# Scale tiles as stationary panels, key/value weights by feature block, two shift tiles on TensorE

## Chip, cores, metric

One Trainium2 chip, one launch on all 8 NeuronCores. Each core computes 132 of the 1056 new frames and reads its weights itself; nothing passes between cores. The time is device microseconds of the slowest core.

## What is computed

One layer of a streaming encoder: two RMS norms, each modulated by a conditioning vector, latent attention and a short convolution, a gated feed-forward. The part that matters here:

```python
mod = jax.nn.silu(c) @ w_ada + b_ada          # 1024 -> 6 x 1024, for prompt and sample
sh1, sc1, g1, sh2, sc2, g2 = jnp.split(mod[:, None, :], 6, axis=-1)
h = rms_norm(x, norm_mix_g) * (1 + sc1) + sh1
proj = h @ w_in                                # query, key/value latent, rotary key, convolution
...
latent = rms_norm(c_kv, kv_norm_g)
k_rope_new = apply_rope(k_r[:, :, None, :], pos)[:, :, 0, :]
```

Every core needs the latents and rotary keys of all 1024 frames ("slots"), but queries and the rest of `proj` for its own 132 frames and two neighbours alone.

## The kernel before

Features lie on the 128 partitions in 8 blocks (KD), tokens along the free axis. x is given as XK, 8 blocks of 128x1024 slots. `w_ada` makes 48 tiles of 128 outputs, 512 KB each: 8 of scale 1 ("gain"), 8 of shift 1, and 32 more.

**Front stage.** (1) The 8 gain tiles run on TensorE (`first_gain`, L512): the two conditioning columns CS are stationary, the weights move, 2 x 512 columns a tile. Four tiles fill rows of a bank, ScalarE copies them (L888), TensorE turns them into columns (L524), VectorE adds bias and gain (L1181, L1169), so A1 comes in two halves of 4 blocks. (2) For each block k, ScalarE scales the slots' 892 other columns by A1 and rounds them (`slot_hi`, L904), VectorE takes the rest (`slot_lo`, L1192), and `kv_product(k)` (L563 to L565) adds hi x hi, hi x lo and lo x hi for three 128-wide key/value panels and two halves of 446 slots: 18 matmuls a block, 144 in all, into 6 banks. The panels' own rounding and rest are `weight_hi` (L909) and `weight_lo` (L1205), 512 KB a panel. (3) Squares of the slots (L895, L1200) are summed by L585 (stationary 128x128, two moving columns of ones), become a norm by a square root (L935) and a reciprocal (L1239), are spread over the partitions by L544 and copied to RSLOT (L939). (4) The own tokens: VectorE scales them by the norm into HO (L1246), ScalarE applies gain and shift (L947), TensorE multiplies by the three panels (L628, 48 records in two halves; the second needs shift tiles 4 to 7). (5) All other `w_ada` tiles run on VectorE as multiply and sum over the conditioning COND, spread over the partitions (`half_ada`, L1149), two passes a tile; the 8 shift tiles come first. The input panels (L534) follow L628.

**Order.** Every engine's list is written out by hand. SyncE issues all loads in the order of `load_order` (L101) into a ring of 12 panels RAW; panel g waits until panel g - 12 has been used. Key/value weights and slots are slipped in by WEIGHTS_AFTER and SLOTS_AFTER, the conditioning as a load spread over 128 partitions (1 MB written) ahead of slot 2. The slots' hi/lo pairs have a ring of three. A matmul on float32 shows as two records, one on rounded float32 as one.

## Time and profile before

| | us |
|---|---|
| runs: median (lowest to highest of 3) | 361.44 (360.24 to 362.97) |
| the profiled execution | 360.86 |
| its span, slowest core (core 1) | 359.1 |
| spans of the 8 cores | 356.4 to 359.1 |
| TensorE, VectorE, ScalarE busy of the span | 315.0, 199.1, 126.6 |

The span is from the first to the last instruction. A row of a timeline gives start, duration, engine, line, operation, tiles and count, and in brackets the idle time ahead of it and what ended that. [...]

### The profile page before, as it was taken

The page shows a single profiled execution, that of the slowest core. Times are in us where ns is not written, and L with a number is a line of the kernel's source. Part 1 is how long each engine was busy: PE and PEld are TensorE (multiplying, and loading weights), DVE is VectorE, ACT ScalarE, POOL GpSimd, SP SyncE. Part 2 cuts the span into 40 slices and gives each one's busy share as a digit, 9 for nine tenths or more (in the row PEclk, how much of TensorE's full clock was granted, in tenths as well). Part 3 has the DMA queues.
Part 4 walks back from the last instruction along what each step waited for, and adds up shares of the span by engine and source line. Part 5 has one row for each costly group of instructions (what it writes and reads, how often), then busy time and mean ns, then how long its engine had stood idle before and what let it go on. Part 6 is the DMA issues. An engine that isn't in the chain of part 4 may idle for free.

```text
span 359.1 us, 6708 instructions; the slowest of 8 cores (356.4 to 359.1 us)
## 1 busy us (share of the span) xinstructions
PE 315.0 (88%) x2320; PEld 287.4 (80%) x2320; DVE 199.1 (55%) x371; ACT 126.6 (35%) x258; POOL 39.7 (11%) x27
## 2 busy tenths in 40 slices
PE   1887988969989999978886886999999999999991
PEld 0156477869979988867886886889999999999990
DVE  0165577967988597884888859283453330011013
ACT  1174362438320477284768521750000000000002
POOL 0000000000010000031587800000000000011010
PEclk9998998989999999995999999999999999999998
DMA  7999999845679974994022238998999999999501
GB/s 178 323 308 340 342 296 379 262 117 152 201 211 298 306 257 141 292 305 186 15 105 78 100 117 266 292 319 260 315 338 334 349 292 329 348 338 346 179 0 61
DMA packets 24704, 86.83 MB, mean 242 GB/s; under 512 B 2904, under 2 KB 3480, under 8 KB 24544
## 3 DMA queue, kind: packets, MB, share of 16 engines
q1 hardware_dynamic: 24672, 86.41, 74.5%
q8 instruction: 19, 0.31, 0.4%
q14 instruction: 13, 0.11, 0.2%
HBM read 85.70 MB, written 0.70 MB: 241 GB/s over the span
## 4 chain that ended last, share of the span: by engine, by line
PE 54%; DVE 20%; issue 13%; DMA 5%; ACT 4%; SPq 2%; DVEq 1%; ACTq 0%
PE PS L534 25%; PE PS L848 11%; DMA XK<-x_slots 5%; DVE MP L1413 4%; DVE PROD L1149 2%; DVE EARLY_JUNK L1149 2%; PE PS L749 2%; DVE RC L1435 2%; PE PS L512 1%; DVE JUNK L1149 1%; PE PS L628 1%; PE PS L716 1%; PE PS L674 1%; PE PS L675 1%; ACT XA L1096 1%
## 5 line engine op out<-in xcount | busy, mean ns | idle before, releaser
L534 PE MATMUL PS<-H,RAW 128*128 128x132 f32 x640 | 72.7, 276 | 0.5 <-ACT H L1113 0.3
L534 PEld LDWEIGHTS PS<-H,RAW 128*128 128x128 f32 x640 | 72.2, 190 | 1.0 <-issue 1.0
L1532 POOL TENSOR_TENSOR PROD<-RAW,COND 128x1024 f32<-128x1024 f32 x14 | 32.8, 2366 | 74.3 <-DVE PROD L1149 58.5
L848 PE MATMUL PS<-AB,RAW 128*128 128x132 f32 x352 | 40.6, 276 | 0.0
L848 PEld LDWEIGHTS PS<-AB,RAW 128*128 128x128 f32 x352 | 40.1, 190 | 0.0
L534 PE MATMUL PS<-HO,RAW 128*128 128x134 f32 (+1 forms) x288 | 34.6, 278 | 2.2 <-DVE CT L1336 1.6
L534 PEld LDWEIGHTS PS<-HO,RAW 128*128 128x128 f32 x288 | 33.5, 189 | 2.8 <-issue 2.8
L1149 DVE SCALAR_TENSOR_TENSOR PROD<-RAW,COND 128x1024 f32<-128x1024 f32 x26 | 31.8, 1225 | 2.1
L1505 DVE TENSOR_TENSOR AB<-PS,SL 128x132 f32<-128x132 f32 x20 | 5.9, 296 | 44.8 <-PE PS L534 44.8
L1149 DVE SCALAR_TENSOR_TENSOR JUNK<-RAW,COND 128x1024 f32<-128x1024 f32 x24 | 29.3, 1221 | 1.5 <-DVE MOD L1164 0.2
L1119 ACT ACTIVATE SL<-PS 128x132 f32<-128x132 f32 x20 | 5.6, 280 | 63.6 <-PE PS L534 63.6
L1453 DVE SCALAR_TENSOR_TENSOR XN<-PS,MOD,X 128x32 f32<-128x32 f32 (+1 forms) x16 | 3.8, 281 | 36.9 <-PE PS L848 36.9
L563 PE MATMUL PS<-XH,HI 128*128 128x446 f32 x48 | 19.6, 408 | 4.4 <-DVE XH L1192 3.9
L512 PE MATMUL PS<-RAW,CS 128*2 128x512 f32 x32 | 15.8, 645 | 7.9 <-DMA RAW<-w_ada 7.9
L1536 POOL TENSOR_SCALAR H<-XN,VEC 128x132 f32<-128x132 f32 x8 | 4.9, 613 | 139.8 <-DVE XN L1453 139.8
L1149 DVE SCALAR_TENSOR_TENSOR EARLY_JUNK<-RAW,COND 128x1024 f32<-128x1024 f32 x16 | 19.5, 1221 | 0.7
L716 PE MATMUL PS<-QT,KT 100*128 100x132 f32 x128 | 19.3, 301 | 0.2 <-ACT SS L1062 0.2
L564 PE MATMUL PS<-XH,HI 128*128 128x446 f32 x48 | 18.6, 387 | 0.0
L565 PE MATMUL PS<-XH,KVL 128*128 128x446 f32 x48 | 18.6, 387 | 0.0
L716 PEld LDWEIGHTS PS<-QT,KT 100*128 100x128 f32 x128 | 17.7, 211 | 0.5 <-issue 0.3
L512 PEld LDWEIGHTS PS<-RAW,CS 128*2 128x2 f32 x32 | 2.6, 88 | 18.6 <-issue 18.5
L749 PE MATMUL PS<-SS,VV 128*128 128x132 f32 x128 | 17.1, 290 | 0.0
(163 smaller groups left out, 487.4 us busy)
## 6 DMA issues: line engine op xcount, KB each, us to landing
RAW<-w_ada SPq DMA_DIRECT2D x48, 512.0 KB, 9.5
RAW<-w_gu SPq DMA_DIRECT2D x44, 512.0 KB, 10.7
RAW<-w_down SPq DMA_DIRECT2D x22, 512.0 KB, 13.9
RAW<-w_in SPq DMA_DIRECT2D x18, 512.0 KB, 5.4
XK<-x_slots SPq DMA_DIRECT2D x8, 512.0 KB, 19.5
RAW<-w_out SPq DMA_DIRECT2D x8, 512.0 KB, 4.0
RAW<-w_uq SPq DMA_DIRECT2D x8, 384.0 KB, 5.1
RAWK<-w_in SPq DMA_DIRECT2D x3, 512.0 KB, 12.7
```

The costliest lines, as they stand in the source:

```text
L512: mm = pe.matmul(PS[0:2, ROW_BANK, :], CS[:, k, :], RAW[g % NRAW][:, i * HS:(i + 1) * HS], start=k == 0, stop=k == KD - 1)
L534: mm = pe.matmul(dst, RAW[raw_of(s)][:, k * P:(k + 1) * P], t, start=k == 0, stop=k == len(tokens) - 1)
L563: pe.matmul(dst, HI[i][:, c], XH[k % RING][:, 0, xs], start=k == 0, stop=False)
L564: pe.matmul(dst, HI[i][:, c], XH[k % RING][:, 1, xs], start=False, stop=False)
L565: mm = pe.matmul(dst, KVL[i][:, c], XH[k % RING][:, 0, xs], start=False, stop=k == KD - 1)
L716: mm = pe.matmul(PS[:, 3 + t // 3, (t % 3) * W:(t % 3 + 1) * W], KT[0:QC, h, t * P:(t + 1) * P], QT[0:QC, h, :], start=True, stop=True)
L749: mm = pe.matmul(PS[:, VALUE_BANKS[h % 2], 0:W], VV[:, t, h // 2, VH * (h % 2):VH * (h % 2) + 2 * VH], SS[h % 3][:, t, :], start=t == 0, s ...
L848: mm = pe.matmul(PS[:, m % TILES, 0:W], RAW[raw_of(s)][:, b % 8 * P:(b % 8 + 1) * P], AB[:, k, :], start=k == 0, stop=k == NF - 1)
L1149: dve.scalar_tensor_tensor(junk_of(n)[:], RAW[g % NRAW][:], 1.0, COND[:, st, :], ALU.mult, ALU.mult, accum_out=MOD[:, tile_of(n), st:st + ...
L1413: dve.tensor_reduce(MP[:, h % 2, :], SS[h % 3][:].rearrange("p t q -> p q t"), AX_X, ALU.max).then_inc(max_part, 1)
L1435: dve.reciprocal(RC[own, h // 2 % 2, :], PS[other, bank, 0:W]).then_inc(rc_ready, 1)
L1532: pool.tensor_tensor(PROD[st][:], RAW[g % NRAW][:], COND[:, st, :], ALU.mult).then_inc(ada_product, 1)
```

## The change

- **Gain tiles** are stored as 128x128 panels and become stationary, the two columns of CS move (`modulate`): 8 products a tile, result 128x2 in a bank. ScalarE makes A1 of block k directly (`keep_gain`, with B1 = (bias + 1) x norm weight). The turning by TensorE, the row copies and VectorE's `first_gain` go. A1 comes block by block; tile k+1 runs ahead of `kv_product(k)`.
- **Key/value weights** are one array RAWK by feature block, loaded and rounded in pieces of blocks 0, 1, 2 to 3, 4 to 7. The first piece is 192 KB.
- **Loads**: gain 0, piece 0, slot 0, piece 1, gain 1, slot 1 and so on. Slots 0 and 1 are scaled in two halves.
- **Two shift tiles** (0 and 1) run on TensorE like gain tiles; VectorE has six early tiles in place of eight.
- **Conditioning**: 8 KB in one partition, spread by four matmuls with a row of ones (`spread_cond`, banks 3, 4, 5, 7), Silu straight from the banks (`keep_cond`).
- **Order**: square sums and shift 1 stand between the halves of block 6, the spreading of the norms between the halves of block 7. RSLOT is copied in three parts, HO scaled in two. VectorE's CKV of the first bank stands behind two passes of `ada`.

```diff
-ADA_FIRST, ADA_PANELS, ADA_VALUES, ADA_UQ, ADA_HEADS, ADA_OUT, ADA_LAST = KD, 3, 6, 4, HEADS - 1, 4, KD
+ADA_FIRST, ADA_PANELS, ADA_VALUES, ADA_UQ, ADA_HEADS, ADA_OUT, ADA_LAST = 6, 3, 6, 4, HEADS - 1, 4, KD
-N_ADA = 5 * KD
+N_ADA = 6 * KD - KD - 2
+PE_SHIFTS = 2
-GAIN_ROWS = 4
+SUM_COLUMN = 2 * KD
+WEIGHT_PIECES = ((0, 1), (1, 2), (2, 4), (4, KD))
+HALVED = 2
@@ -100,9 +103,9 @@
 def load_order():
...
+    front = "g0 g1 g2 a0 g3 g4 a1 g5 a2 s0 g6 g7 a3 s1 a4 a5"
+    order = [({"g": "gain", "s": "shift", "a": "ada"}[e[0]], int(e[1])) for e in front.split()]
+    ada = iter(range(ADA_FIRST, N_ADA))
@@ -126,8 +129,9 @@
-WEIGHTS_AFTER = {("gain", 3): (0,), ("gain", 4): (1, 2)}
-SLOTS_AFTER = {("gain", 3): (0,), ("gain", 4): (1, 2), ("gain", 7): (3,), ("ada", 1): (4, 5), ("ada", 2): (6, 7)}
+WEIGHTS_FIRST = {("gain", 0): (0,), ("gain", 2): (2,), ("gain", 4): (3,)}
+SLOTS_AFTER = {("gain", n): (n,) for n in range(KD)}
+WEIGHTS_LAST = {("gain", 0): (1,)}
 def after_gate(i):
@@ -141,6 +145,9 @@
+PE_TILES = [("gain", n) for n in range(KD - 2)] + [("shift", 0), ("gain", KD - 2), ("gain", KD - 1), ("shift", 1)]
 def width(s):
@@ -451,18 +470,27 @@
         def _(sp):
+            sp.dma_start(ROW[:].rearrange("p (s d) -> p s d", s=2), d_cond[None]).then_inc(row_loaded, 16)
...
+            src.update({("shift", n): d_ada[KD + n] for n in range(PE_SHIFTS)})
+            src.update({("ada", n): d_ada[KD + PE_SHIFTS + n] for n in range(N_ADA)})
+            def weights(what, table):
+                for i in table.get(what, ()):
+                    a, b = WEIGHT_PIECES[i]
+                    sp.dma_start(RAWK[:, a:b], d_kv[:, a:b]).then_inc(kvw_loaded[i], 16)
@@ -474,14 +502,12 @@
...
+                weights((kind, n), WEIGHTS_FIRST)
+                for k in SLOTS_AFTER.get((kind, n), ()):
+                    sp.dma_start(XK[:, k], d_x[:, k]).then_inc(x_loaded[k], 16)
+                weights((kind, n), WEIGHTS_LAST)
+                if (kind, n) == ("shift", 1):
                     sp.dma_start(IDENT[:], d_ident).then_inc(ident_loaded, 16)
...
+            def modulate(what):
+                g = PLACE[what]
+                i = PE_TILES.index(what)
...
+                if i == 0:
+                    pe.wait_ge(c_ready, 1)
+                elif what[0] == "gain":
+                    pe.wait_ge(gain_ready, what[1])
+                else:
+                    pe.wait_ge(cond_ready, 4)
+                dst = PS[:, *sum_place(what)]
+                for k in range(KD):
+                    mm = pe.matmul(dst, RAW[g % NRAW][:, k * P:(k + 1) * P], CS[:, k, :], start=k == 0, stop=k == KD - 1)
...
+            def spread_cond(n):
+                if n == 0:
+                    pe.wait_ge(row_loaded, 16)
+                pe.matmul(PS[:, COND_BANKS[n], :], ONES[0:1, :], ROW[0:1, n * HS:(n + 1) * HS], start=True, stop=True)\
+                    .then_inc(cond_spread, 1)
             def product(dst, s, tokens, normed=False):
@@ -536,58 +562,62 @@
             pe.wait_ge(consts_set, 2)
-            pe.wait_ge(c_ready, 1)
...
+            def spread_norms(tiles):
+                for t in tiles:
+                    dst = PS[:, NORM_BANK[t // 4], (t % 4) * P:(t % 4 + 1) * P]
...
-            turn_group(0)
...
+            spread_cond(0)
+            spread_cond(1)
+            modulate(("gain", 0))
+            spread_cond(2)
+            spread_cond(3)
+            def kv_product(k, h):
+                piece = sum(k >= a for a, _ in WEIGHT_PIECES)
+                pe.wait_ge(w_lo, piece)
+                pe.wait_ge(x_lo, 2 * k + h + 1 if k < HALVED else k + HALVED + 1)
+                if k == 0 and h == 1:
+                    pe.wait_ge(cond_ready, 3)
+                xs = slice(h * HN, (h + 1) * HN)
+                for i in range(N_KV):
...
+                    whi = HIK[:, k, i, :]
+                    wlo = KVL[:, k, i, :] if i < 2 else KVL2[:, k, :]
+                    pe.matmul(dst, whi, XH[k % RING][:, 0, xs], start=k == 0, stop=False)
+                    pe.matmul(dst, whi, XH[k % RING][:, 1, xs], start=False, stop=False)
+                    mm = pe.matmul(dst, wlo, XH[k % RING][:, 0, xs], start=False, stop=k == KD - 1)
...
+                if k < KD - 1 and h:
-            first_gain(4)
             for k in range(KD):
...
-                    kv_product(k, (0,))
-                    turn_group(1)
-                    kv_product(k, (1,))
...
-                    kv_product(k)
                 if k == KD - 3:
+                    modulate(("shift", 0))
+                if 0 < k < KD - 1:
+                    modulate(("gain", k + 1))
+                kv_product(k, 0)
+                if k == 0:
+                    modulate(("gain", 1))
+                if k == KD - 2:
...
+                    pe.wait_ge(gain_ready, KD)
                     mm.then_inc(slot_sum, 1)
...
+                    modulate(("shift", 1))
+                if k == KD - 1:
+                    pe.wait_ge(ident_loaded, 16)
                     pe.wait_ge(slot_rstd, 1)
-                    spread_norms(0)
-                    spread_norms(1)
+                    pe.wait_ge(mod_kept, 1)
+                    spread_norms(range(4))
+                    spread_norms(range(4, 8))
+                kv_product(k, 1)
             def latent_sums():
@@ -883,9 +913,19 @@
...
+            def keep_cond(n):
+                act.wait_ge(cond_spread, n + 1)
+                act.activation(COND[:].rearrange("p s d -> p (s d)")[:, n * HS:(n + 1) * HS], PS[:, COND_BANKS[n], :], ACT.Silu)\
+                    .then_inc(cond_ready, 1)
+            def keep_gain(k):
+                i = PE_TILES.index(("gain", k))
+                act.wait_ge(ada_done, i + 1)
+                act.wait_ge(base_ready, 1)
+                act.activation(A1[:, k, :], PS[:, *sum_place(("gain", k))], ACT.Identity, scale=vec(V_NMIX + 2 * k), bias=B1[:, 2 * k:2 * k + 1])\
+                    .then_inc(gain_ready, 1)
             def square_slots(k):
@@ -897,52 +937,62 @@
             def slot_hi(k):
...
+                act.wait_ge(gain_ready, k + 1)
...
+                for a, b in ((0, HN), (HN, NO)) if k < HALVED else ((0, NO),):
...
+            def weight_hi(n):
+                a, b = WEIGHT_PIECES[n]
+                act.wait_ge(kvw_loaded[n], 16)
+                act.activation(HIK[:, a:b], RAWK[:, a:b], ACT.Copy).then_inc(w_hi, 1)
+            keep_cond(0)
+            keep_cond(1)
             weight_hi(0)
-            keep_row(0)
+            keep_gain(0)
             slot_hi(0)
+            keep_cond(2)
+            keep_cond(3)
             weight_hi(1)
-            weight_hi(2)
+            keep_gain(1)
             slot_hi(1)
             square_slots(0)
             square_slots(1)
-            act.wait_ge(cond_loaded, 16)
...
+            weight_hi(2)
+            keep_gain(2)
             slot_hi(2)
             square_slots(2)
+            keep_gain(3)
             slot_hi(3)
+            weight_hi(3)
             square_slots(3)
+            keep_gain(4)
+            slot_hi(4)
             square_slots(4)
-            keep_row(1)
-            slot_hi(4)
+            keep_gain(5)
+            slot_hi(5)
             square_slots(5)
-            slot_hi(5)
+            keep_gain(6)
+            slot_hi(6)
             square_slots(6)
-            slot_hi(6)
             square_slots(7)
+            keep_gain(7)
+            slot_hi(7)
             act.wait_ge(consts_set, 2)
             act.wait_ge(slot_sum, 1)
-            slot_hi(7)
...
+            for n, (a, b) in enumerate(((0, WH), (WH, HS), (HS, NS))):
+                act.wait_ge(slot_spread, b // NS + 1)
+                act.activation(RSLOT[:, a:b], PS[:, NORM_BANK[a // HS], a % HS:a % HS + b - a], ACT.Copy).then_inc(rslot_kept, 1)
-            act.wait_ge(h_step, 1)
             for k in range(KD):
...
+                    act.wait_ge(h_step, k // HALF_KD + 1)
+                    act.wait_ge(mod_kept, 2 + k // HALF_KD)
...
             def slot_lo(k):
...
+                dve.wait_ge(gain_ready, k + 1)
+                for n, (a, b) in enumerate(((0, HN), (HN, NO)) if k < HALVED else ((0, NO),)):
+                    dve.wait_ge(x_hi, 2 * k + n + 1 if k < HALVED else k + HALVED + 1)
@@ -1199,54 +1241,69 @@
...
+            def weight_lo(n):
+                k = slice(*WEIGHT_PIECES[n])
+                dve.wait_ge(w_hi, n + 1)
+                dve.tensor_tensor(KVL[:, k], RAWK[:, k, 0:2], HIK[:, k, 0:2].bitcast(F32), ALU.subtract)
+                dve.tensor_tensor(KVL2[:, k], RAWK[:, k, 2], HIK[:, k, 2].bitcast(F32), ALU.subtract).then_inc(w_lo, 1)
+            def pe_shifts():
+                dve.wait_ge(ada_done, len(PE_TILES))
+                for n in range(PE_SHIFTS):
+                    ins = dve.tensor_tensor(MOD[:, SH1 + n, :], PS[:, *sum_place(("shift", n))], vec(V_BADA + 2 * (SH1 + n), 2), ALU.add)
+                ins.then_inc(mod_kept, 1)
             def shift_ready(part):
...
+                add_bias(SH1 + (part * HALF_KD or PE_SHIFTS), SH1 + k.stop, 2 + part)
+            def scale_own(part):
+                k = slice(HALF_KD * part, HALF_KD * (part + 1))
+                dve.tensor_tensor(HO[:, k, 0:WH], XK[:, k, 0:WH], RSLOT[:, 0:WH].unsqueeze(1).broadcast_to([P, HALF_KD, WH]), ALU.mult)\
+                    .then_inc(h_step, 1)
             weight_lo(0)
-            first_gain(0)
             slot_lo(0)
             weight_lo(1)
-            weight_lo(2)
             slot_lo(1)
             add_squares(1)
+            weight_lo(2)
             slot_lo(2)
+            add_squares(2)
             ada()
-            add_squares(2)
             slot_lo(3)
             add_squares(3)
-            half_ada()
+            weight_lo(3)
+            slot_lo(4)
+            ada()
+            slot_lo(5)
             add_squares(4)
-            first_gain(1)
-            slot_lo(4)
             half_ada()
             add_squares(5)
-            slot_lo(5)
+            slot_lo(6)
             half_ada()
             add_squares(6)
-            slot_lo(6)
+            add_squares(7)
+            slot_lo(7)
             half_ada()
-            add_squares(7)
-            ada()
+            pe_shifts()
             dve.wait_ge(slot_dev, 1)
             dve.reciprocal(RT[:], RT[:]).then_inc(slot_rstd, 1)
+            half_ada()
+            dve.wait_ge(mod_kept, 1)
+            shift_ready(0)
+            dve.wait_ge(rslot_kept, 1)
+            scale_own(0)
+            scale_own(1)
             ada()
-            slot_lo(7)
-            ada()
-            shift_ready(0)
...
-            dve.wait_ge(rslot_kept, 2)
...
+            dve.wait_ge(rslot_kept, 3)
             dve.wait_ge(kv_full, 1)
             dve.tensor_tensor(CKV[:, 0, PIECES[0]], PS[:, 0, 0:HN], RSLOT[:, PIECES[0]], ALU.mult).then_inc(ckv_kept, 1)
-            ada()
             ada()
             shift_ready(1)
```

## Rows read from the trace of the kernel before

**Rows 1.** The spans of the cores: us from first to last instruction, mean granted clock.

```profile
core 1: 359.1 us, clock 0.967
...
core 7: 356.4 us, clock 0.972
```

**Rows 2.** The chain of waits, core 1: start us, us, what, from the front stage's end.

```profile
76.28 4.49 PE PS L628 x24
```

**Rows 3.** Timeline of TensorE, core 7: start us, us, engine line op, count, idle before.

```profile
73.71 4.53 PE L628 MATMUL PS<-HO,RAWK 128*128 128x135 f32 x24 [2.89 <-ACT HO L947]
```

**Rows 4.** Timeline of TensorE, core 1, the same columns, 0 to 77 us.

```profile
7.88 8.59 PE L512 MATMUL PS<-RAW,CS 128*2 128x512 f32 x16 [7.88 <-DMA RAW<-w_ada]
...
20.84 0.44 PE L563 MATMUL PS<-XH,HI 128*128 128x446 f32 x1 [0.56 <-DVE XH L1192]
...
31.62 0.57 PE L565 MATMUL PS<-XH,KVL 128*128 128x446 f32 x1
...
34.97 0.37 PE L565 MATMUL PS<-XH,KVL 128*128 128x446 f32 x1
...
36.47 5.31 PE L512 MATMUL PS<-RAW,CS 128*2 128x512 f32 x12
...
48.31 0.44 PE L563 MATMUL PS<-XH,HI 128*128 128x446 f32 x1 [1.52 <-DVE XH L1192]
...
50.21 0.36 PE L563 MATMUL PS<-XH,HI 128*128 128x446 f32 x1
...
55.51 0.37 PE L565 MATMUL PS<-XH,KVL 128*128 128x446 f32 x1
...
64.48 1.95 PE L544 MATMUL PS<-IDENT,RT 128*128 128x128 f32 x16
66.18 0.45 PE L563 MATMUL PS<-XH,HI 128*128 128x446 f32 x1
...
69.72 0.36 PE L565 MATMUL PS<-XH,KVL 128*128 128x446 f32 x1
```

**Rows 5.** Timeline of VectorE, core 1, the tail of the front stage.

```profile
67.93 1.28 DVE L1246 TENSOR_TENSOR HO<-XK,RSLOT 128x1072 f32<-128x1072 f32 x1
69.12 0.62 DVE L1248 TENSOR_TENSOR CKV<-PS,RSLOT 128x446 f32<-128x446 f32 x1
69.65 1.22 DVE L1149 SCALAR_TENSOR_TENSOR EARLY_JUNK<-RAW,COND 128x1024 f32<-128x1024 f32 x1
...
72.32 1.22 DVE L1149 SCALAR_TENSOR_TENSOR EARLY_JUNK<-RAW,COND 128x1024 f32<-128x1024 f32 x1
...
74.99 0.17 DVE L1164 TENSOR_TENSOR MOD<-MOD,VEC 128x8 f32<-128x8 f32 x1
```

**Rows 6.** Stretches of core 1: from:to, length, TensorE busy, clock, DMA share, GB/s.

```profile
5.00:35.00 30.00, 23.29 (x76) 0.94 0.98 322
32.00:34.00 2.00, 2.00 (x7) 0.50 1.00 320
```

**Rows 7.** Timeline of TensorE, core 6, at the square sums.

```profile
57.47 1.92 PE L585 MATMUL PS<-ONES,SQS 128*128 128x2 f32 x16 [1.51 <-DVE SQS L1200]
59.25 0.45 PE L563 MATMUL PS<-XH,HI 128*128 128x446 f32 x1
```

**Rows 8.** Timeline of ScalarE, core 1.

```profile
19.12 1.23 ACT L904 ACTIVATE XH<-XK,A 128x446 fp32r<-128x446 f32 x2 [1.96 <-DVE A L1169]
...
35.59 1.04 ACT L904 ACTIVATE XH<-XK,A 128x892 fp32r<-128x892 f32 x1 [4.92 <-DMA XK<-x_slots]
...
65.63 0.60 ACT L939 ACTIVATE RSLOT<-PS 128x512 f32<-128x512 f32 x1 [3.45 <-PE PS L544]
...
75.26 2.78 ACT L947 ACTIVATE HO<-HO,MOD,A 128x32 f32<-128x32 f32 x8 [3.12 <-DVE MOD L1164]
```

**Rows 9.** Timeline of TensorE, core 3, at the square sums.

```profile
55.10 1.92 PE L585 MATMUL PS<-ONES,SQS 128*128 128x2 f32 x16 [1.50 <-DVE SQS L1200]
```

**Rows 10.** Stretch of core 3 behind them, the columns of rows 6.

```profile
58.00:61.00 3.00, 3.00 (x9) 0.50 1.02 386
```

More of the change, by code:

```diff
@@ L101, in load_order @@
 def load_order():
-    ada = iter(range(N_ADA))
-    order = [("gain", n) for n in range(HALF_KD + 1)] + [("ada", next(ada))] + [("gain", n) for n in range(HALF_KD + 1, KD)]
-    order += [("ada", next(ada)) for _ in range(ADA_FIRST - 1)]
+    front = "g0 g1 g2 a0 g3 g4 a1 g5 a2 s0 g6 g7 a3 s1 a4 a5"
+    order = [({"g": "gain", "s": "shift", "a": "ada"}[e[0]], int(e[1])) for e in front.split()]
+    ada = iter(range(ADA_FIRST, N_ADA))
     for n in range(KQ):
@@ L197, in build @@
         RAW = [at(f"RAW{n}", [P, KD * P]) for n in range(NRAW)]
-        HI = [at(f"HI{n}", [P, KD * P], F32R) for n in range(N_KV)]
+        hi0 = top[0]
+        HIK = at("HIK", [P, KD, N_KV, P], F32R)
+        UVH = at("UVH", [P, KD * P], F32R, hi0)
         COND = at("COND", [P, 2, D])
@@ L266, in build @@
         top[0] = hhl0 + 4 * 2 * NO * RING
-        RAWK = [at(f"RAWK{n}", [P, KD * P]) for n in range(N_KV)]
+        RAWK = at("RAWK", [P, KD, N_KV, P])
         SQL = [at(f"SQL{n}", [P, KKV, (HN, HN, W)[n]], F32, hhl0 + 3584 * n) for n in range(3)]
@@ L314, in build @@
         kv_full = sem("kv_full")
-        kvw_loaded = [sem(f"kvw_loaded{n}") for n in range(N_KV)]
+        kvw_loaded = [sem(f"kvw_loaded{n}") for n in range(len(WEIGHT_PIECES))]
         h_step = sem("h_step")
@@ L438, in junk_of, with sum_place @@
             return EARLY_JUNK if n < ADA_FIRST else PROD[0] if n < FROM_HEADS else JUNK
+        def sum_place(what):
+            c = SUM_COLUMN + 2 * PE_TILES.index(what)
+            return (SUMS if what[0] == "gain" else SHIFT_BANK), slice(c, c + 2)
         def in_bank(n):
@@ L463, in _ @@
                     before, m = STREAM[g - NRAW]
-                    if before == "gain":
-                        sp.wait_ge(ada_done, m + 1)
+                    if before in ("gain", "shift"):
+                        sp.wait_ge(ada_done, PE_TILES.index((before, m)) + 1)
                     elif before == "ada":
@@ L545, in spread_norms @@
                 mm.then_inc(slot_spread, 1)
-            for n in range(GAIN_ROWS):
-                first_gain(n)
-            turn_group(0)
-            def kv_product(k, halves=(0, 1)):
-                c = slice(k * P, (k + 1) * P)
-                pe.wait_ge(x_lo, k + 2 if k else 1)
-                order = [(h, i) for i in range(N_KV) for h in halves] if k == 0 else [(h, i) for h in halves for i in range(N_KV)]
-                for h, i in order:
-                    xs = slice(h * HN, (h + 1) * HN)
-                    dst = PS[:, 3 * h + i, 0:HN]
-                    if k == 0 and h == 0:
-                        pe.wait_ge(w_lo, i + 1)
-                    if k == 0 and h == 1:
-                        pe.wait_ge(x_lo, 2)
-                    pe.matmul(dst, HI[i][:, c], XH[k % RING][:, 0, xs], start=k == 0, stop=False)
-                    pe.matmul(dst, HI[i][:, c], XH[k % RING][:, 1, xs], start=False, stop=False)
-                    mm = pe.matmul(dst, KVL[i][:, c], XH[k % RING][:, 0, xs], start=False, stop=k == KD - 1)
+            spread_cond(0)
@@ L1157, in add_bias @@
             def add_bias(a, b, count):
-                last = b - 1 if b <= KD else b - 1 - KD
+                last = b - 1 - PE_SHIFTS if b <= KD else b - 1 - PE_SHIFTS - KD
                 dve.wait_ge(ada_summed, vector_sums(last))
@@ L1207, in shift_ready @@
+            def pe_shifts():
[3 more added lines that the diff above has]
+                ins.then_inc(mod_kept, 1)
             def shift_ready(part):
                 k = slice(HALF_KD * part, HALF_KD * (part + 1))
-                add_bias(SH1 + k.start, SH1 + k.stop, 3 + part)
+                add_bias(SH1 + (part * HALF_KD or PE_SHIFTS), SH1 + k.stop, 2 + part)
```

122 lines of the change are left out of this document (33 added, 89 removed).

## The prediction

> **What bounds the kernel now.** I read the cores first: all eight end within 2.7 us of each other, the slowest is core 1 with 359.1 us [rows 1]. Then I read the chain of waits, for where it enters the part that the change touches. Everything up to the own-token product (L628) is the front stage: scale tiles, eight key/value steps, slot norms. The chain enters the last half of L628 at 76.28 us and leaves it, 4.49 us later, at 80.77, straight for the input panels [rows 2]. Does a shift of that point reach the end? Two cores tell. Core 7 ends L628 at 73.71 + 4.53 = 78.2 us and its span is 356.4; core 1 ends it at 80.77 and its span is 359.1 [rows 1 to 3]. 2.5 us there are 2.7 us at the end. So the forecast is the shift of the end of L628 on the slowest core.
>
> Next the timeline of TensorE in that stage [rows 4]. The reader is to see three stretches. TensorE sits idle till the first scale tile lands at 7.88 us, works through four of them in 8.59 us, and begins the key/value matmuls at 20.84. Those end at 69.72 + 0.36 = 70.1 us. In between they are dense: from 50.21 to 55.51 us 26 matmuls start 0.204 us apart. 144 of them are 29.4 us of a 49 us stretch. The rest is four scale tiles (three of them take 5.31 us from 36.47 on, less the overlap of the last, so 1.75 us each), sums, norms, waits for slots, and stretches at the lower clock. After 70.1 come two halves of L628, the second waiting for the last shift tiles on VectorE [rows 4, 5].
>
> Last the granted clock [rows 6]. It is 0.50 (1.2 GHz) from 32 to 34 us, and there nine matmuls (31.62 to 34.97) take 3.35 us for 1.84: one fall costs 1.5 to 1.7 us; I take 1.6.
>
> **The change part by part.** *Scale tiles.* A tile was 4 matmuls of 512 columns, 1.75 us. Now it is 8 products with a 128x128 stationary panel and 2 moving columns, which is just what the square sums of L585 are: 16 records. On core 6, which held its clock through them, the next matmul starts 59.25 - 57.47 = 1.78 us after their first [rows 7]. So the tile itself costs nothing more at full clock. At half clock both forms about double: four of the old tiles took 8.59 us where 4 x 1.75 = 7.0 would do. I count 1.87 a tile, with 0.09 for the restart of the product behind it. The turning of rows (L524) and ScalarE's 512-column copies go; eight 2-column ScalarE reads come, about 0.2 us each, off the path since each gain is asked for one step ahead.
>
> *Two shift tiles on TensorE.* They add 2 x 1.87 = 3.7 us to TensorE and take four passes of 1.33 us (69.65 to 72.32 is two) from VectorE [rows 5].
>
> *Start.* One scale tile, the first weight block (0.2 MB) and slot 0 now suffice for the first product, in place of four tiles and 0.5 MB of weights. Scale tile 0 lands at 7.9 as before. Slot 0 is complete after 1.35 MB of the queue. Before, slot 3, with 9.6 MB queued up to it, ended ScalarE's wait at 35.59 us, and the transfers ran at 322 GB/s; 8.25 MB less are 25.6 us less, so slot 0 lands at about 10.0, say 10.4 [rows 6, 8]. ScalarE's half and VectorE's half follow, 0.65 us each with a handoff (1.23 us for two) [rows 8]. So the first product could start at 12.0. But TensorE must first do scale tile 0 and the conditioning products 2 and 3 (four records of 512 columns). At the full clock that is 1.9 + 1.75, over by 11.6; at half clock 3.4 + 3.4, over by 14.7. The old first tiles ran slow at this very time: 8.59 us is 1.6 over. Products 0 and 1 run before 7.9 us but are followed by a wait. For the slowest core I take half clock: start at 15.0, against 20.84.
>
> *Key/value stage.* From there TensorE has 144 x 0.204 = 29.4, nine tiles (gains 1 to 7, shifts 0 and 1) 9 x 1.87 = 16.8, square sums 1.9, spreading of norms 1.7 (64.48 to 66.18) [rows 4], some 0.3 of restarts: 50.0 us, so 65.0 if it is never kept waiting and the clock holds. Would it wait? Slot 7 is complete after 12.2 MB (12.7 before), by the same reckoning (12.2 - 9.6) / 0.322 = 8.1 us after 35.6, at 43.7 us, and its step begins after 55. ScalarE and VectorE need 1.0 and 1.1 us a slot, plus squares and weight pieces, about 4 us of each 5.5 us step. So the transfers that set the pace of before (a slot awaited until 35.59 us) are covered by TensorE's own work, and that cover is what the earlier start buys. TensorE becomes the bound of the stage.
>
> *The clock.* Here the trace speaks against the change. Idle time alone, the 1.52 us before 48.31 us on core 1, is followed by matmuls 0.204 us apart, so the clock held [rows 4]. 1.50 us of idle followed by the two-column sums of L585 brought it to 0.50 on seven of the eight cores; core 3 stands for them (the sums from 55.10 to 57.02, then 0.50 from 58 to 61), core 6 is the one that held [rows 7, 9, 10]. So such matmuls keep TensorE busy in the record but count for less. Single tiles between two product halves have 3.7 us of dense work around them; two places have two such tiles back to back: shift 0 with gain 6, and the sums with shift 1. I take one fall at each: 2 x 1.6 = 3.2. Key/value end: 68.2 us.
>
> [...]
>
> *Tail.* Norms are spread before the last half product, shift_ready(0) stands ahead of the scalings, and VectorE owes two tiles behind them. From the start of the spreading: 1.15 to ScalarE's copy (65.63 - 64.48), 0.3 for a copy of 134 columns and 0.1 handoff, two scalings of half of 1.28 each (1.4 with overhead), two passes 2.67, CKV 0.62, two passes 2.67, bias 0.27 until ScalarE (75.26 - 74.99), 1.02 until TensorE (76.28 - 75.26), and half of L628 at full clock about 3.0 [rows 2, 4, 5, 8]: 13.2 us. The last half product ends 1.7 + 1.84 + 0.1 = 3.65 after the same start. So L628 ends 9.5 us after the key/value end, against 10.7 before, where its second half ran slow (4.49 us). In those 9.5 us TensorE waits twice (about 2 us for CKV, which before was written ahead of the passes, and 1.5 for the shift), so I add 0.7 for a fall on some cores. L628 ends at 68.2 + 9.5 + 0.7 = 78.4 us: 2.4 earlier than 80.77.
>
> *At nothing:* the smaller weight packets, the absent 1 MB broadcast of the conditioning, the new split of slot 1. They change when transfers land, and TensorE's queue covers those by 5 us and more after 20 us; uncovered, the 0.2 MB pieces would cost under 1 us.
>
> **Sum.** Span 359.1 - 2.4 = 356.7. The profiled execution was 360.86, 1.8 outside the span, and lies 0.6 under the median of the runs, 361.44. I take 0.3 back for handoffs that I left out: 361.4 - 2.1 = 359.3 us.
>
> **The rivals.**
> *B: the clock holds.* Against it is core 3 [rows 9, 10]; for it that core 6 held, and that single tiles sit inside dense work. Then 15.0 + 50.0 + 9.5 = 74.5, 6.3 earlier: 355.1 us. [...]
> *C: slower, the clock falls at almost every tile.* The place is each tile between two halves of products. Ten two-column groups; seven falls, each a half-clock stretch that may be followed by a second where more such tiles come (1.6 to 3.2 us, say 2.4): 16.8 us. L628 ends at 74.5 + 16.8 = 91.3, 10.5 later: 372 us. It decides from the fourth fall on: 6.3 us of slack are four falls at 1.6. For it: seven cores of eight. Against it: each of those falls had 1.5 us of idle ahead, which the new order lacks.
> *D: no gain.* The stage ends sooner but the end of L628 does not, as VectorE (scalings, four passes, CKV) is late by two more passes, or the first panels after it wait for ring slots that the last two VectorE tiles free. For it: the second half of L628 waited for VectorE already. Against: VectorE has four passes fewer. 361.4 us.
>
> **How the numbers follow.** The forecast case 0.45, B 0.20, C 0.15, D 0.20. A measurement of this kernel can tell about 1% (3.6 us) from no change. The forecast's own range is 357 to 362 (none to three falls beyond mine or short of it). Faster by over 1% (under 357.8): B and a sixth of the forecast case, 0.27. Slower by over 1%: C and the upper edge, 0.16. Within 1%: 0.57. The range takes in B and reaches into the mild form of C with six falls (74.5 + 9.6 + 0.7, 4 later): 354.5 to 365.5.
>
> **What would show it.** The first key/value product at 12 to 15 us; no wait for slots on TensorE after 20 us; two-column tiles at 1.8 us at clock 1.00 and 3.4 at 0.50; their neighbours at 0.204 or 0.37 us apart; key/value end near 68, L628's end near 78. I am wrong if the clock row shows more than three falls between 20 and 70 us or none, if TensorE idles in the stage, or if the end of L628 moves and the span doesn't.

## The result and the profile after

The changed kernel is slower: 375.57 us median of four runs against 360.88 us beside it, ratio 1.0192 (interval 1.0119 to 1.0264). A second chip gave 368.02 us against 360.74 us, ratio 1.0194 (1.0147 to 1.0240). Some runs of most kernels here had cores at a lower clock than usual and took longer, two of the four behind 375.57 us among them; the ratios and intervals leave all such runs out. The profiled execution took 369.44 us. I had forecast 359.3 us, and the measured time lies above the forecast range too.

The spans of the cores, to be read against [rows 1]:

```profile
core 0: 363.0 us, clock 0.973
core 1: 354.7 us, clock 0.978
core 2: 367.5 us, clock 0.960
core 3: 356.5 us, clock 0.972
core 4: 356.7 us, clock 0.971
core 5: 357.4 us, clock 0.978
core 6: 363.9 us, clock 0.973
core 7: 363.8 us, clock 0.973
```

The eight no longer end within 2.7 us. Four end at 354.7 to 357.4, which is where the forecast span of 356.7 lies, and four at 363.0 to 367.5. All run the same instructions on data of the same size. The time is that of the slowest core, so any one late core is enough: over the seven runs of this kernel that the ratios rest on, 24 of 56 cores went beyond 360 us, and no run was without one.

TensorE's timeline on the slowest core, core 2, with the columns of [rows 4]. L544 is the new scale or shift tile, L551 the spreading of the conditioning, L591 to L593 the key/value products, L611 the square sums, L570 the norms, L658 the own tokens (L628 before):

```profile
4.59 3.75 PE L551 MATMUL PS<-ROW,ONES 1*128 1x512 f32 x4 [4.59 <-DMA ROW<-cond]
8.27 3.57 PE L544 MATMUL PS<-CS,RAW 128*128 128x2 f32 x16
11.77 3.77 PE L551 MATMUL PS<-ROW,ONES 1*128 1x512 f32 x4
15.48 0.74 PE L591 MATMUL PS<-XH,HIK 128*128 128x446 f32 x1
...
18.99 3.41 PE L544 MATMUL PS<-CS,RAW 128*128 128x2 f32 x16
...
33.62 0.56 PE L591 MATMUL PS<-XH,HIK 128*128 128x446 f32 x1
34.00 0.39 PE L592 MATMUL PS<-XH,HIK 128*128 128x446 f32 x1
...
35.04 1.84 PE L544 MATMUL PS<-CS,RAW 128*128 128x2 f32 x16
...
67.03 2.54 PE L544 MATMUL PS<-CS,RAW 128*128 128x2 f32 x16
...
75.69 1.95 PE L570 MATMUL PS<-IDENT,RT 128*128 128x128 f32 x16
...
85.46 3.01 PE L658 MATMUL PS<-HO,RAWK 128*128 128x135 f32 x24 [1.18 <-ACT HO L997]
```

And on core 1, the fastest:

```profile
14.52 0.74 PE L591 MATMUL PS<-XH,HIK 128*128 128x446 f32 x1
...
18.03 1.91 PE L544 MATMUL PS<-CS,RAW 128*128 128x2 f32 x16
...
59.10 0.55 PE L591 MATMUL PS<-XH,HIK 128*128 128x446 f32 x1
...
63.08 1.95 PE L570 MATMUL PS<-IDENT,RT 128*128 128x128 f32 x16
...
72.85 3.00 PE L658 MATMUL PS<-HO,RAWK 128*128 128x135 f32 x24 [1.18 <-ACT HO L997]
```

Both start the first product within 1 us of each other and neither has an idle row from 8 us to the tail. The difference is the clock. It is given as a share: 1.00 is full clock, 0.50 half clock. Core 1's products take 0.57 us up to the one at 17.66 us, and its second tile already takes 1.91 us: the clock came up at 18.2 us. Core 2 stays at half clock until 34.0 us; there the products go from 0.57 to 0.39 us, and the tiles from 3.41 to 1.84. L658 ends at 85.46 + 3.01 = 88.5 us on core 2 and at 75.9 on core 1, 12.6 us apart; the spans are 12.8 apart.

The clock column is a trap here. Three stretches of core 2, with the columns of [rows 6]:

```profile
25.00:30.00 5.00, 5.00 (x22) 1.00 0.98 316
...
52.00:62.00 10.00, 10.00 (x49) 0.66 0.86 282
54.50:61.30 6.80, 6.80 (x22) 0.50 0.85 311
```

The column reads 1.00 from 25 to 30 us. But products took 0.57 us there and started 0.37 us apart (25.00, 25.38), just as in the third line, where it reads 0.50 (56.44, 56.81). After 34.2 us, where it reads 1.00 again, they took 0.36 to 0.37 us and started 0.21 apart (34.22, 34.43), and a tile took 1.84 us, where the one that started at 25.75 took 3.41. So from 25 to 30 us core 2 ran at half clock, and the column does not show it. In the trace of this run the first clock record of a core starts at its first rise, at 18.2 us on core 1 and at 34.0 us on core 2. Ahead of it the column read 1.00 in every stretch that I took: from 15 to 17.5 us it does so on all eight cores, with products of 0.57 or 0.58 us behind the first on each. Up to the first rise I go by durations alone. The falls after it are in the column: 6.8 us at 0.50, from 54.5 to 61.3 us, make the 0.66 of the second line.

Add up, for each core, the time of its first rise and the half-clock stretches after it up to 90 us: H. Core 1 has 18.2 + 3.4 = 21.6, core 2 has 34.0 + 13.6 = 47.6. An estimate from core 1, span = 343.9 + 0.5 H, gives 367.7 for core 2 (367.5 measured), and over the 16 cores of the two profiled runs of this kernel it misses by up to 1 us on 15 and by 2.1 on one. So what sets the cores of this kernel apart is time at half clock, and nearly nothing else. Why the clock is down is the question of the experiments.

### The profile page after: what moved, and what is told of

Its sections match the earlier page's. It is cut to its first block, busy times and chain, and to the rows that moved or that the text cites. A ratio compares the mean times of both kernels' runs of the same rounds, so it can differ in the third digit from the quotient of the medians.

```text
span 367.5 us, 6999 instructions; the slowest of 8 cores (354.7 to 367.5 us)
## 1 busy us (share of the span) xinstructions
PE 334.0 (91%) x2440; PEld 315.6 (86%) x2440; DVE 194.8 (53%) x369; ACT 129.4 (35%) x270; POOL 39.8 (11%) x27
## 4 chain that ended last, share of the span: by engine, by line
PE 69%; DVE 17%; issue 9%; ACT 2%; DMA 1%; DVEq 1%; ACTq 0%; SPq 0%
PE PS L560 25%; PE PS L878 11%; PE PS L544 6%; PE PS L591 4%; PE PS L592 3%; PE PS L593 3%; DVE MP L1470 3%; PE PS L779 3%; PE PS L551 2%; DVE PROD L1199 2%; PE PS L746 2%; DVE RC L1492 1%; DVE JUNK L1199 1%; DVE EARLY_JUNK L1199 1%; PE PS L703 1%
## 5 line engine op out<-in xcount | busy, mean ns | idle before, releaser
L544 PEld LDWEIGHTS PS<-CS,RAW 128*128 128x128 f32 x160 | 25.1, 241 | 1.8 <-issue 1.5
L544 PE MATMUL PS<-CS,RAW 128*128 128x2 f32 x160 | 24.2, 283 | 0.0
L591 PE MATMUL PS<-XH,HIK 128*128 128x446 f32 x48 | 23.3, 485 | 0.0
L1234 DVE SCALAR_TENSOR_TENSOR XH<-XK,A,XH 128x892 fp32r<-128x892 f32 (+1 forms) x10 | 9.4, 960 | 23.3 <-ACT XH L944 23.2
L592 PE MATMUL PS<-XH,HIK 128*128 128x446 f32 x48 | 21.8, 454 | 0.0
L593 PE MATMUL PS<-XH,KVL 128*128 128x446 f32 x48 | 21.6, 451 | 0.0
L779 PE MATMUL PS<-SS,VV 128*128 128x132 f32 x128 | 19.6, 316 | 0.0
L746 PE MATMUL PS<-QT,KT 100*128 100x132 f32 x128 | 18.4, 291 | 0.2 <-ACT SS L1112 0.2
L779 PEld LDWEIGHTS PS<-SS,VV 128*128 128x128 f32 x128 | 18.3, 225 | 0.0
## 6 DMA issues: line engine op xcount, KB each, us to landing
RAW<-w_down SPq DMA_DIRECT2D x22, 512.0 KB, 14.1
XK<-x_slots SPq DMA_DIRECT2D x8, 512.0 KB, 17.5
```

The lines of the kernel that those rows point to most:

```text
L544: mm = pe.matmul(dst, RAW[g % NRAW][:, k * P:(k + 1) * P], CS[:, k, :], start=k == 0, stop=k == KD - 1)
L591: pe.matmul(dst, whi, XH[k % RING][:, 0, xs], start=k == 0, stop=False)
L592: pe.matmul(dst, whi, XH[k % RING][:, 1, xs], start=False, stop=False)
L593: mm = pe.matmul(dst, wlo, XH[k % RING][:, 0, xs], start=False, stop=k == KD - 1)
L746: mm = pe.matmul(PS[:, 3 + t // 3, (t % 3) * W:(t % 3 + 1) * W], KT[0:QC, h, t * P:(t + 1) * P], QT[0:QC, h, :], start=True, stop=True)
L779: mm = pe.matmul(PS[:, VALUE_BANKS[h % 2], 0:W], VV[:, t, h // 2, VH * (h % 2):VH * (h % 2) + 2 * VH], SS[h % 3][:, t, :], start=t == 0, s ...
```

## The experiments

Theory T: the two-column tiles (and the one-row conditioning products ahead of them) hardly count as work for the clock, so that it can stay down at the start, where a tile follows each of the first two half products (nine matmuls each). Rivals: the later falls alone set the time (F); the order of the loads or of the engines behind the tiles is late; the one-row products alone are the culprit.

**Tiles 1 and 2 moved.** Both halves of block 0 run back to back and tile 1 follows.

```diff
             for k in range(KD):
...
-                if k == 0:
-                    modulate(("gain", 1))
...
+                if k == 0:
+                    modulate(("gain", 1))
```

> Both halves of key/value block 0 run back to back, scale tile 1 behind them instead of between them; nothing else changes. Theory T (two-column tiles count for little, and at half clock a half product of 3.6 us between two tiles of 3.4 us is too short to bring the clock up): the granted clock reaches 1.00 on every core by about 22 us, where the changed kernel needs 18 to 34 us; the cores that took 363 to 367 us take 355 to 359, so the slowest is near 358. Rival W (the slow cores are slow for a reason outside the order of the matmuls, and the low clock only shows it): the spans stay in two groups, 355 to 357 and 363 to 367, and the clock of some cores comes up only at 33 us. Rival D (the start waits for data): the clock comes up early but the gain is lost to a wait of TensorE behind scale tile 1 for block 1, 2 us or more on every core, spans 357 to 360.

Measured: 364.22 us, ratio 1.0126 (1.0073 to 1.0180), spans 358.5 to 362.2. Timeline and stretches of core 2:

```profile
19.53 1.84 PE L544 MATMUL PS<-CS,RAW 128*128 128x2 f32 x16
22.02 1.92 PE L544 MATMUL PS<-CS,RAW 128*128 128x2 f32 x16 [0.65 <-ACT A L927]
```

```profile
24.50:27.90 3.40, 3.40 (x11) 0.50 0.98 314
...
48.40:55.20 6.80, 6.80 (x22) 0.50 1.02 317
```

With 18 products in a row the clock rises by 17.4 to 20.0 us on all eight cores, and the two groups are gone. But tiles 1 and 2 now stand together, and the clock falls at the second or behind it (22.5 to 25.2 us over the eight cores), as it does at shift 0 and gain 6 (48.1 to 50.7 us). My expectation missed by about half: I wrote 358 us for the slowest core, and it came down from 367.5 to 362.2. Pairs of tiles are the rest.

**Wide tiles.** The same tiles, each matmul moving 128 columns (the two columns repeated) in place of 2. The results lie at other columns of their banks to make room; nothing else differs.

```diff
-                dst = PS[:, *sum_place(what)]
+                bank, c = sum_place(what)
+                dst = PS[:, bank, c.start:c.start + WIDE]
...
-                    mm = pe.matmul(dst, RAW[g % NRAW][:, k * P:(k + 1) * P], CS[:, k, :], ...)
+                    mm = pe.matmul(dst, RAW[g % NRAW][:, k * P:(k + 1) * P], CS[:, k, :].unsqueeze(1).broadcast_to([P, WIDE // 2, 2]), ...)
```

> Each scale and shift tile on TensorE moves 128 columns (the two conditioning columns repeated 64 times) instead of 2; the result is read from the first two, the work of the loads of stationary panels is the same. Theory T: a tile costs 1.8 us at full clock as before, but counts as dense work: the clock is at 1.00 by 11 to 18 us on all cores, does not fall at the two places where two-column groups stand back to back (42 to 54 us, 60 to 68 us), and the slowest core takes 353 to 356. Rival P (it is the loading of stationary panels, not the number of columns, that keeps the clock down): no change in when the clock comes up or falls, slowest core 363 to 367. Rival C (128 columns cost time): tiles of 3.5 us at full clock, 15 us more, over 370.

Measured: 356.36 us, ratio 0.9894 (0.9862 to 0.9925), spans 351.4 to 354.2. Core 3, the slowest:

```profile
18.32 2.90 PE L546 MATMUL PS<-CS,RAW 128*128 128x128 f32 x16
...
22.89 1.95 PE L546 MATMUL PS<-CS,RAW 128*128 128x128 f32 x16
...
62.74 1.95 PE L573 MATMUL PS<-IDENT,RT 128*128 128x128 f32 x16
...
68.78 2.54 PE L661 MATMUL PS<-HO,RAWK 128*128 128x135 f32 x20 [1.79 <-DVE CKV L1309]
...
72.51 3.01 PE L661 MATMUL PS<-HO,RAWK 128*128 128x135 f32 x24 [1.18 <-ACT HO L1000]
```

More work (1.95 us a tile for 1.84) and 3% less time than the change. The clock is up by 10.6 to 20.3 us (two of the early cores lose it once more, for 3.4 us, at 14.1 and 14.6 us), and no core falls between 20 and 150 us. This is the decisive run: loads, order and one-row products are those of the change, only what the tiles move differs. So neither the order nor the one-row products alone make the loss, and it is not the loading of the stationary panels either, which is the same.

> As the kernel with 128 columns, but 32. Theory T: in between; falls at the back-to-back places rarer than with 2 columns, the start up by 18 to 24 us; slowest core 355 to 363. If the columns count in proportion it is nearer to the 2-column form (363), if any filled stretch counts it is like 128 (355). Rival P: as the changed kernel.

The same with 32 columns: 364.64 and 365.74 us in two runs. In the profiled one, seven cores end at 353.7 to 357.6 and one, core 3, at 363.1. Tile 1 on core 0, then tile 2 on core 3, whose clock rose at 33.0 us:

```profile
17.82 2.26 PE L546 MATMUL PS<-CS,RAW 128*128 128x32 f32 x16
```

```profile
24.62 3.46 PE L546 MATMUL PS<-CS,RAW 128*128 128x32 f32 x16
```

In the second run four of the eight cores end at 363.3 to 364.0. Five late cores of 16 against 24 of 56 with two columns do not show that 32 columns help the start. What they do show is smaller: cores 0, 1 and 7 had no fall between 20 and 150 us, which no core had with two columns.

**The conditioning first.** `modulate(("gain", 0))` moved behind the four `spread_cond`, so that eight one-row records of 512 columns run without a gap.

> All four conditioning products (one row, 512 columns each, 1.9 us each at half clock) run ahead of scale tile 0. In time they are 7.5 us without a gap, from 3.4 to 11 us. Theory T with columns alone: the clock is at 1.00 by 11 us, tile 0 runs at full clock, the first key/value product starts at 13.5, the slowest core takes 356. Theory T with rows (a product with one active row counts as little as one with two columns; the changed kernel kept half clock from 10.8 to 14.3 us in spite of such products): the clock stays at 0.50 beyond 14 us and the spans keep two groups, 355 to 367. Rival W: also no change, so this run parts columns from rows and not T from W.

Measured: 370.1 us, ratio 1.0273 (1.0225 to 1.0320). Core 3:

```profile
3.56 7.16 PE L551 MATMUL PS<-ROW,ONES 1*128 1x512 f32 x8 [3.56 <-DMA ROW<-cond]
10.65 3.57 PE L544 MATMUL PS<-CS,RAW 128*128 128x2 f32 x16
...
26.67 3.41 PE L544 MATMUL PS<-CS,RAW 128*128 128x2 f32 x16
```

7.16 us of 512-column products did not raise the clock: the following tile still takes 3.57 (3.57 or 3.58 on all eight cores), and the rise comes at 35.0 us here, at 19.8 to 35.4 over the cores. These products move 512 columns, but have one row (1*128). In the kernel before, four tiles with 512 columns and 128 rows stood at this place [rows 4], and its clock was up at 10.0 to 13.1 us on every core. (The first key/value product of this run waits 2.21 us for VectorE, so its time is no measure of the clock alone.)

**Later falls in the kernel before.** The square sums of L585 with 128 columns in place of 2.

```diff
-                        mm = pe.matmul(PS[:, SUMS, 2 * t:2 * t + 2], SQS[:, t * P:(t + 1) * P], ONES[:, 0:2], start=True, stop=True)
+                        mm = pe.matmul(PS[:, SUMS, 2 * t:2 * t + P], SQS[:, t * P:(t + 1) * P], ONES[:], start=True, stop=True)
```

> The kernel before with one edit: its square sums (L585) move 128 columns of ones instead of 2 (each product overwrites the columns behind its own two, which the next one then fills). Theory T: the sums cost 1.9 us as before but count as dense work, so the clock no longer falls at 55 to 59 us, where it fell on seven of eight cores and cost 1.6 us for each 3.4 us at half clock; spans 1.5 to 3 us shorter on those cores, slowest near 357, ratio 0.993 to 0.997. Rival G (it was the 1.5 us gap ahead of the sums that made it fall): the falls stay, ratio 1.000. Rival W: ratio 1.000 too, with the falls gone or not.

Measured: ratio 0.9992 (0.9962 to 1.0021). The fall behind the sums [rows 9, 10], at 55.8 to 58.8 us on seven cores before, is gone: no core falls between 33 and 75 us. So the two-column form makes it, and not the 1.5 us gap ahead, which is still there. But the slowest core gained nothing, where I had expected a ratio of 0.993 to 0.997. Core 0:

```profile
57.44 2.02 PE L585 MATMUL PS<-ONES,SQS 128*128 128x128 f32 x16 [1.49 <-DVE SQS L1200]
...
70.24 3.00 PE L628 MATMUL PS<-HO,RAWK 128*128 128x135 f32 x24 [1.18 <-ACT HO L947]
76.14 4.67 PE L628 MATMUL PS<-HO,RAWK 128*128 128x135 f32 x24 [2.90 <-ACT HO L947]
```

and core 0 of the kernel before at the same place:

```profile
71.53 2.93 PE L628 MATMUL PS<-HO,RAWK 128*128 128x135 f32 x24
77.19 3.01 PE L628 MATMUL PS<-HO,RAWK 128*128 128x135 f32 x24 [2.73 <-ACT HO L947]
```

The products end 2.6 us sooner, 1.2 of it goes into a wait for HO ahead of L628, the last half starts 1.05 sooner, and it runs slow (4.67 for 3.01): 80.8 for 80.2 us. Five cores are at half clock in L628 like this one, and on three of them (0, 5 and 6) that is new; cores 1, 2 and 7 have no fall from 30 to 150 us and end at 355.0 to 355.6. On those three the fall that was removed ahead of a wait came back behind it (76.2, 76.7 and 75.4 us), and the slowest core sets the time.

**A filled start.** Two-column tiles, but 13 dummy products with 128 rows and columns from 1.5 us on, four more behind tile 0 and conditioning products 0 and 1, and conditioning products 2 and 3 moved into block 0, with ScalarE's reading of all four moved back to match.

```diff
+            fill(13)
+            modulate(("gain", 0))
             spread_cond(0)
             spread_cond(1)
-            modulate(("gain", 0))
-            spread_cond(2)
-            spread_cond(3)
+            fill(4)
```

> The changed kernel with its two-column tiles, but the start of TensorE is filled: 13 dummy products of 128 rows and 128 columns from 1.3 us on, then scale tile 0, two conditioning products, four dummies, and the other two conditioning products behind scale tile 1 and block 0. Theory T: the clock is at 1.00 on all cores by 7 to 11 us; tile 0 takes 1.8 us, the first key/value product starts at 12 to 13; afterwards single tiles between halves hold the clock as on core 1 of the changed kernel, falls at the back-to-back places only; slowest core 353 to 357, from 367. Rival W: two groups as before, 363 and more. If single tiles also let the clock fall in this order (two two-column groups in the first 10 us), the clock falls once at 15 to 20 us and the slowest core is near 360.

Measured: 367.55 us (one run), spans 360.9 to 366.0. Core 2, timeline and a stretch:

```profile
1.50 4.66 PE L576 MATMUL PS<-ONES 128*128 128x128 f32 x26 [1.50 <-DVE EPSC L1232]
6.45 1.92 PE L544 MATMUL PS<-CS,RAW 128*128 128x2 f32 x16 [0.28 <-DMA RAW<-w_ada]
```

```profile
11.50:25.20 13.70, 12.03 (x36) 0.50 1.02 319
```

My expectation missed. The clock was up at 4.6 to 7.7 us on all cores, and fell on all of them by 11.5. So it is not only that the clock starts low: here it was up and fell among the first tiles and one-row products. It comes back for 3.4 us once or twice and stays up for longer only from 30.2 to 35.0 us on.

**Which tiles.** On one chip, beside the changed kernel itself: 128 columns for tiles 0 and 1 alone, for the other eight alone, and for all ten less the two shift tiles.

> The changed kernel as it is, as the measure for the runs beside it. Theory T (the half clock at the start lasts to 18 us on some cores and to 34 us on the others): the cores fall in two groups again, spans 354 to 358 and 362 to 368 us, ratio to before 1.01 to 1.025, and a core's clock first reaches 1.00 before 25 us where its span is short and after 30 us where it is long. Rival F (the later falls between 45 and 70 us set the time): spans go with the number of later falls and not with the first time at 1.00.

> Only scale tiles 0 and 1 move 128 columns, the other eight move 2. T: the clock is at 1.00 by 20 us on all cores, no core shows 33 us, and what is left are single falls of 3.4 to 6.8 us at 45 to 70 us (1.6 to 3.2 us each): spans 354 to 359, time 357 to 361, ratio 0.99 to 1.00. F: the later falls stay, so 365 or more. With all ten tiles wide it was 356.4.

```diff
-                dst = PS[:, bank, c.start:c.start + WIDE]
+                cols = WIDE if i < 2 else 2
+                dst = PS[:, bank, c.start:c.start + cols]
```

> Tiles 0 and 1 move 2 columns, the other eight 128. T: the half clock at the start lasts past 18 us on some cores, though not to 33, since tile 2 at about 25 us no longer holds it down; no fall between 45 and 70 us; the slowest core is 3 to 5 us over that of the kernel with ten wide tiles: time 358 to 362, ratio 0.995 to 1.005. F: no later falls, so the full gain: 356.5.

The same with `i >= 2`.

| 128 columns | time, us | ratio to before |
|---|---|---|
| no tile | 368.02 | 1.0194 (1.0147 to 1.0240) |
| tiles 0 and 1 | 362.64 | 1.0043 (1.0019 to 1.0067) |
| tiles 2 to 9 | 359.67 | 0.9969 (0.9945 to 0.9992) |
| all ten (another chip) | 356.36 | 0.9894 (0.9862 to 0.9925) |

In the kernel itself two cores rose late this time (32.6 and 34.0 us), and they are the slow ones (366.1 and 362.2); the six that rose by 18.4 us ended at 354.1 to 357.6. F is out. With tiles 0 and 1 wide every core rises by 19.7 us; with the others wide three cores take to 26. Timeline of core 5 and one of its stretches with tiles 0 and 1 wide, then its timeline with the others wide:

```profile
41.97 4.25 PE L547 MATMUL PS<-CS,RAW 128*128 128x2 f32 x32
```

```profile
45.00:52.00 7.00, 7.00 (x23) 0.53 1.02 259
```

```profile
24.62 2.77 PE L547 MATMUL PS<-CS,RAW 128*128 128x128 f32 x16
...
47.22 3.73 PE L547 MATMUL PS<-CS,RAW 128*128 128x128 f32 x32
```

The first two tiles are worth 1.5%, the other eight 2.25%, each alone. I had put the start ahead: 357 to 361 us was expected for the first two and 362.64 came. What is left there are the later falls: I expected single ones of 3.4 to 6.8 us, and five of the eight cores are at half clock twice for 6.8 us, between 44 and 67 us. And "the start" is not tiles 0 and 1 alone. The rise at 34 us comes after tile 2; with that tile wide, the late cores rise at 26 us, in its middle (2.77 us), and the falls at the pair from 47.22 on are gone as well.

**The shifts back on VectorE**, with wide tiles: PE_SHIFTS = 0, ADA_FIRST = 8, and the two more tiles of VectorE put one ahead of its wait for RSLOT and one into the tail.

> Ten wide tiles become eight: both shift tiles go back to VectorE, as before the change. TensorE has 2 x 1.95 = 3.9 us less in the stage; VectorE has four passes of 1.33 us more, two in its idle time and two in the tail before the last half product (+2.7 us). If TensorE bounds the stage and VectorE the tail, the sum is -1.2 us: time 355 to 357, ratio 0.985 to 0.99, against 356.4 with ten. Rival (moving the shifts to TensorE is what the change gains by, as VectorE is late): 359 or more.

Measured: 359.02 us, ratio 0.9958 (0.9934 to 0.9981), at the rival's end. Core 5, the slowest:

```profile
59.68 1.95 PE L573 MATMUL PS<-IDENT,RT 128*128 128x128 f32 x16
...
66.79 2.55 PE L658 MATMUL PS<-HO,RAWK 128*128 128x135 f32 x20 [1.91 <-DVE CKV L1305]
73.19 5.74 PE L658 MATMUL PS<-HO,RAWK 128*128 128x135 f32 x24 [3.85 <-ACT HO L997]
```

The norms start 3.1 us sooner than with ten wide tiles (62.74). But the last half waits 3.85 us for 1.18, as computed, and in that wait, at 72.0 us, the clock falls: 5.74 us for 3.01. From the norms to the end of L658 it is 19.3 us for 12.8. My sum had the 2.7 us of passes, not the 2.7 us of the clock nor the 1.1 that the first half loses in its own waits. Against 0.9894 with ten wide tiles (on another chip), giving the two shift tiles to TensorE is sound: it shortens a wait that was paid twice here.

**A better tail.** Wide tiles, and one `ada()` of VectorE (two passes) moved from behind `scale_own` to ahead of its wait for RSLOT.

> The kernel with 128-column tiles, and two of VectorE's four late passes moved ahead of its wait for the copied norms, where it was idle for 3.0 us. Reading of the tail (the end of L628's second half hangs on VectorE's passes, not on TensorE): the second half starts 2.6 us earlier against the key/value end, spans 2 to 2.6 us shorter than with 128-column tiles alone (slowest near 352). Rival (the half is held by ScalarE's HO blocks or by the CKV wait of 1.8 us): 0 to 1 us.

Measured: 355.31 and 357.31 us, ratio 0.9848 (0.9779 to 0.9917). Core 0:

```profile
59.62 1.95 PE L573 MATMUL PS<-IDENT,RT 128*128 128x128 f32 x16
...
63.23 2.96 PE L661 MATMUL PS<-HO,RAWK 128*128 128x135 f32 x24
66.93 3.00 PE L661 MATMUL PS<-HO,RAWK 128*128 128x135 f32 x24 [0.75 <-ACT HO L1000]
```

The wait for CKV (1.79 us) is gone, and the tail takes 10.3 us in place of 12.8. It is faster than both kernels; against the wide tiles alone the intervals overlap. I had expected the slowest core near 352 us and it ended at 355.1 in the profiled run, so the 2.5 us of the trace are not shown as time.

> All of it: 128-column tiles, 128-column square sums, filled start, early passes. Theory T: no half clock between 8 and 75 us on any core; the first key/value product at 12 to 13, key/value end near 63, end of L628 near 70; slowest core 348 to 350, ratio to the kernel before 0.970 to 0.978. If TensorE then waits for transfers (slot 7 at 44 us, block 7 asked for near 52), it would not show: 8 us of slack. Rival: the start is bound by tile 0 and slot 0, not by the clock, so the fill brings only 1 us over 128-column tiles with early passes: ratio 0.983.

Wide tiles, wide sums, early passes and the filled start together: 356.18 us (one run), where 348 to 350 for the slowest core was expected. In the profiled one cores 1 and 5 fell at 12 us again, right behind the filled start. On the other six the clock was up at 6.5 to 7.6 us and stayed up beyond 130 us. With two-column tiles behind the same filled start it had fallen on all eight by 11.5 us, so what the tiles move matters for a clock that is up, too. Whether the filled start saves time stays open.

## Why the prediction was wrong

- *What bounds the kernel.* Right. The end of L658 carries through: 12.6 us between cores there are 12.8 in the spans.
- *Start.* The first product was forecast at 15.0 us and came at 14.2 to 15.5. Slot 0, the pieces and the handoffs were priced well, and TensorE ran at half clock ahead of it as assumed (tile 0 took 3.54 to 3.58 us). ScalarE's read of a gain (L927) took 0.35 us for my estimate of 0.2.
- *Key/value stage, work.* Forecast 50.0 us. Core 1 has 14.52 to 66.9 = 52.4 us, of which 7.0 us at half clock lost 3.5: 48.9. A tile is 1.84 (forecast 1.87 with its restart). TensorE never waited for a slot. Right.
- *Key/value stage, clock. This is the step that failed.* "For the slowest core I take half clock: start at 15.0", and from there "65.0 if it is never kept waiting and the clock holds", plus two falls of 1.6. On core 2 the half clock went on from 15.5 to 34.0 us, 18.5 us in which 9.3 are lost and for which the sum had nothing; and the falls lasted 13.6 us, 6.8 lost for 3.2. (A fall of twice the length that I took stood in the kernel before: core 0 is at half clock behind the sums from 58.5 to 65.4 us. The 1.2 GHz in the prediction is what the rows give by column: nine products of 446 columns in 3.35 us at 0.50 are 1.20 columns a ns [rows 4, 6].) That is some 13 us more, less about 3 that other terms were too high: L658 ended 10.1 us after the forecast 78.4, and the span was 10.8 over 356.7.
- *The argument behind it.* "Single tiles between two product halves have 3.7 us of dense work around them" is measured at full clock and speaks of a clock that is up. There it was right: no core fell at a single tile once it was up and past the start. But between tiles 1 and 2 there are not even 18 products but nine, from 22.26 to 25.75 us on core 2. For a clock that is down, the wide-tile run shows that the two-column tile can keep it down. I asked where the clock falls and never whether it rises. The row for the question was there: the old start had four tiles of 512 columns, 8.59 us [rows 4], and I priced them as slow work to be replaced, without asking what the clock, up at 10.0 to 13.1 us, had come up on.
- *Tail.* Forecast 13.2 us from the norms to the end, measured 12.8 on cores 1 and 2, with the two waits where they were named (1.80 and 1.18 us). Right.
- *Rival B*, 355.1 us if the clock holds: with wide tiles that is what happens, 356.36.
- *Rival C*, 372 us, had 0.15. Its time (369.4 profiled) and its cause were nearest, its form was not: no seven falls, one long missing rise, on some cores. It deserved more, since a maximum over eight cores asks how the worst of them fares.
- *Rival D*, no gain since VectorE is late: not so here, though the wide sums in the kernel before show the mechanism at work there.

The profile's busy column does not tell the clock in this case: TensorE has no idle row on core 2 from 8 to 34 us and ran at half clock throughout (tiles of 3.41 to 3.57 us), while with 128 columns in the tiles every core was at full clock by 20.3 us.

## What to carry to other kernels

When an edit puts matmuls with very few moving columns, or with one active row, between others, ask first what brings the clock up and not only what lets it fall: here core 2 stayed at half clock until 34.0 us with a tile behind each of the first two half products, and until 35.4 us in the run with the one-row products ahead of tile 0. Moving 128 repeated columns costs 0.1 us for 16 records (1.95 for 1.84), and here it brought every core to full clock by 20.3 us. And take work off VectorE where TensorE waits for it: with 3.85 us of waiting in place of 1.18, the wait was paid here once as idle time and once more as slow matmuls behind it (5.74 us for 3.01).

## What was not expected of the hardware

- Equal programs on equal cores part into two groups by the clock alone: rises at 17.1 to 24.0 us or at 32.6 to 34.0. What decides for a core is open; the late cores differ from run to run.
- Eight one-row records of 512 columns, 7.16 us without a gap, raised the clock on no core: the tile behind them took 3.57 or 3.58 us on all eight, and the rises came at 19.8 to 35.4 us, against 17.1 to 34.0 us where tile 0 stands among them. Whether 32 columns do better than two at the start is not shown.
- A clock that is up at 4.6 to 7.7 us was no help with two-column tiles behind it: it fell by 11.5 us on every core. With 128 columns it held on six of eight.
- Ahead of the first rise the clock column read 1.00 while core 2 of the changed kernel ran tiles in 3.41 us and products 0.37 us apart, which is their spacing where the column reads 0.50 too; there a tile took 3.42 us (core 0 with tiles 1 and 2 moved, from 23.27 us).
